# Last expert's weight pieces in two transfers each, and a final norm by token tile

**Profiler page.** One profiled execution on the slowest core, in us unless ns is written; L12 is line 12 of the kernel. 1 busy time (PEld: TensorE's weight loads), 2 busy tenths in 40 slices (PEclk: granted clock), 3 DMA queues, 4 the chain that ended last, 5 costly groups with the idle time before them and its releaser, 6 DMA issues.

```text
span 1338.7 us, 15035 instructions
## 1 busy us (share of the span) xinstructions
PE 1254.4 (94%) x6309; PEld 621.6 (46%) x6309; DVE 281.2 (21%) x686; ACT 146.7 (11%) x328; POOL 11.8 (1%) x39
## 2 busy tenths in 40 slices
PE   7999999899999999999999998899999899999986
PEld 6868887475854333433343333333333334333321
DVE  1143224321113112211121111112211121221111
ACT  2123323100310000000000000000000000000001
POOL 1000000000000000000000000000000000000000
PEclk9998999899999999999999999999999999999999
DMA  9972323236447999999999999999999999999995
GB/s 322 262 260 99 110 79 127 87 129 233 164 154 291 428 427 428 428 401 428 429 427 430 428 427 429 428 429 427 428 430 427 428 430 427 427 428 428 427 428 226
DMA packets 62114, 456.79 MB, mean 341 GB/s; under 512 B 5564, under 2 KB 16376, under 8 KB 37112
## 3 DMA queue, kind: packets, MB, share of 16 engines
q1 hardware_dynamic: 61400, 454.06, 83.3%
q0 software_dynamic: 672, 2.10, 0.4%
HBM read 455.10 MB, written 1.05 MB: 341 GB/s over the span
## 4 chain that ended last, share of the span: by engine, by line
PE 57%; DMA 40%; DVE 1%; ACT 1%; issue 1%; SPq 0%; DVEq 0%
DMA ring<-in_w_gu_dram 40%; PE ps L1197 23%; PE ps L825 14%; PE ps L832 8%; PE ps L1174 2%; PE ps L1190 2%; PE ps L985 1%; PE ps L1260 1%; PE ps L814 1%; PE ps L893 1%; PE ps L1281 0%; PE ps L1128 0%; PE ps L876 0%; PE ps L1110 0%; DMA r_x<-in_x_dram 0%
## 5 line engine op out<-in xcount | busy, mean ns | idle before, releaser
L1197 PE MATMUL ps<-ring,r_memT 128*64 128x512 f32 x1280 | 285.7, 595 | 38.3 <-DMA ring<-in_w_gu_dram 37.6
L1197 PE MATMUL ps<-ring,r_kx 128*64 128x512 f32 x1024 | 226.8, 595 | 0.8 <-DVE r_kx L1843 0.8
L1197 PEld LDWEIGHTS ps<-ring,r_memT 128*64 128x64 f32 x1280 | 89.2, 137 | 229.0 <-issue 158.2
L1197 PE MATMUL ps<-r_odd,r_memT 128*64 128x512 f32 x768 | 170.0, 594 | 13.0 <-DMA r_odd<-in_w_gu_dram 12.9
L1831 DVE TENSOR_SCALAR r_ga<-ps 128x512 f32<-128x512 f32 x32 | 22.1, 691 | 678.6 <-PE ps L1197 678.6
L825 PE MATMUL ps<-r_odd,ring 128*128 128x256 f32 x640 | 144.8, 386 | 0.0
L1197 PEld LDWEIGHTS ps<-ring,r_kx 128*64 128x64 f32 x1024 | 72.2, 137 | 153.3 <-issue 143.1
L825 PEld LDWEIGHTS ps<-r_odd,ring 128*128 128x128 f32 x640 | 123.0, 194 | 19.4 <-issue 2.5
L1197 PEld LDWEIGHTS ps<-r_odd,r_memT 128*64 128x64 f32 x768 | 54.3, 137 | 125.9 <-issue 98.0
L770 ACT ACTIVATE r_ga<-r_ga 128x512 f32<-128x512 f32 x32 | 20.1, 630 | 517.9 <-DVE r_ga L1831 517.9
L1174 PE MATMUL ps<-r_dm,r_x 128*128 128x128 f32 x512 | 65.5, 282 | 1.7 <-DVE r_dm L1761 1.7
(11 more groups left out here) (317 smaller groups left out, 730.4 us busy)
## 6 DMA issues: line engine op xcount, KB each, us to landing
ring<-in_w_gu_dram SPq DMA_DIRECT2D x80, 2048.0 KB, 25.5
ring<-in_w_down_dram SPq DMA_DIRECT2D x64, 2048.0 KB, 21.1
r_odd<-in_w_gu_dram SPq DMA_DIRECT2D x45, 2048.0 KB, 27.5
ring<-in_w_in_dram SPq DMA_DIRECT2D x8, 2048.0 KB, 12.5
r_odd<-in_w_gu_dram SPq DMA_DIRECT2D x6, 1024.0 KB, 9.0
ring<-in_w_k_x_dram SPq DMA_DIRECT2D x2, 2048.0 KB, 10.2
ring<-in_w_v_x_dram SPq DMA_DIRECT2D x2, 2048.0 KB, 7.7
ring<-in_w_o_mix_dram SPq DMA_DIRECT2D x2, 2048.0 KB, 8.3
```

Of the source, the lines that this page charges most:

```text
L1197: last = mm(ps[n * SLOTS:(n + 1) * SLOTS, bk, :], stationary_, moving(n), start=start, stop=stop, skip_group_check=True)
```

**Timings so far.**

| what | value |
|---|---|
| time, median of 3 runs (lowest to highest) | 1340.11 us (1338.27 to 1340.58) |
| profiled execution: its time, its span | 1340.44 us, 1338.7 us |
| TensorE matmuls busy | 1254.4 us (94% of the span) |
| VectorE, ScalarE busy | 281.2 us (21%), 146.7 us (11%) |
| bytes moved, mean rate | 456.79 MB, 341 GB/s |
| chain that ended last, by engine | PE 57%, DMA 40%, DVE 1%, ACT 1%, issue 1% |
| largest link of it | transfers of gate/up weights to the ring, 40% |

**Task.**

```python
def expert_block(args):                       # 32 experts, top 4 of them for each token
    xb, e = args
    gu = xb @ w_gu[e] + b_gu[e]               # w_gu[e] is 1024 x 2048
    g, u = gu[:, :D_FF], gu[:, D_FF:]
    g = jnp.minimum(g, SWIGLU_LIMIT)
    u = jnp.clip(u, -SWIGLU_LIMIT, SWIGLU_LIMIT)
    return ((u + 1.0) * (g * jax.nn.sigmoid(SWIGLU_ALPHA * g))) @ w_down[e] + b_down[e]
...
y = jnp.zeros((n_tok + 1, D), y_buf.dtype).at[buf_tok].add(y_buf * buf_w[:, None].astype(y_buf.dtype))
...
def rmsnorm(x, g):
    xf = x.astype(jnp.float32)
    y = xf * lax.rsqrt(jnp.mean(xf * xf, axis=-1, keepdims=True) + EPS)
    return (y * g.astype(jnp.float32)).astype(x.dtype)
return rmsnorm(x, g_final)                    # x already holds x + moe_ffn(...)
```

**Change tried.** The last three pieces of the last expert are issued as two transfers of 1 MB each, with a semaphore for the second half, and TensorE waits for that half only when it comes to its rows. The scatter signals after each token tile; for each tile ScalarE sums the squares and takes the root (scale 1/D and the eps as bias are now part of that activation), VectorE takes the reciprocal and scales in two halves of 512 columns, and each half is stored by itself. The square root table is loaded ahead of the last copy of an expert's output instead of behind it.

```diff
+            def last_others():
+
+                for j in range(HEADS, 6):
+                    s = eslot[EXPERT_PIECES[j]]
+                    sp.wait_ge(freed[s], NE - 1)
+                    n = 2 if j < 4 else 4
+                    dst = ring[:, s].rearrange("p (k n) -> p k n", k=n)
+                    src = gu_dram[NE - 1, j] if j < 4 else dn_dram[NE - 1, j - 4]
+                    sp.dma_start(dst[:, 0:n // 2], src[:, 0:n // 2]).then_inc(loaded[s], 16)
+                    sp.dma_start(dst[:, n // 2:n], src[:, n // 2:n]).then_inc(rest_loaded[j - HEADS], 16)
...
-            others(NE - 1)
+            last_others()
...
             for t in range(TT):
-                sp.wait_ge(out_ready, t + 1)
-                sp.dma_start(out[0, t * P:(t + 1) * P], x_tok[:, t]).then_inc(out_sem, 16)
-            sp.wait_ge(out_sem, 16 * TT)
+                for n in range(2):
+                    part = slice(n * 512, (n + 1) * 512)
+                    sp.wait_ge(out_ready, 2 * t + n + 1)
+                    sp.dma_start(out[0, t * P:(t + 1) * P, part], x_tok[:, t, part]).then_inc(out_sem, 16)
+            sp.wait_ge(out_sem, 16 * 2 * TT)
...
-            def block_steps(i):
+            def block_steps(i, last=False):
                 act.wait_ge(g_limited, i + 1)
                 nc.scalar.activation(sig, gact, ACT.Sigmoid, scale=1.702).then_inc(sig_done, 1)
                 act.wait_ge(pt_done, i + 1)
                 nc.scalar.activation(scat, ps[:, GBK, 0:T], ACT.Copy).then_inc(scat_ready, 1)
+                if last:
+                    square_root_table()
                 act.wait_ge(freed[eslot["dn1"]], i + 1)
                 nc.scalar.activation(y_slot, ps[:, ZBK, :], ACT.Copy).then_inc(yslot_ready, 1)
...
-            with act.Fori(1, NE) as i:
+            with act.Fori(1, NE - 1) as i:
                 block_steps(i)
+            block_steps(NE - 1, True)
...
-            square_root_table()
-            act.wait_ge(scattered, nblk)
+                square_root_table()
+            act.wait_ge(eps_ready, 1)
             for t in range(TT):
-                nc.scalar.activation(r_hT[:, t * D:(t + 1) * D],
-                                     ps[:, YB + 2 * t:YB + 2 * t + 2, :].rearrange("p b n -> p (b n)"), ACT.Square,
-                                     accum_out=ss[:, t:t + 1]).then_inc(fin_sq, 1)
-            act.wait_ge(fin_v, 1)
-            nc.scalar.activation(std[:, 0:2], msq[:, 0:2], ACT.Sqrt).then_inc(fin_std, 1)
+                act.wait_ge(scattered[t], nblk)
+                link(nc.scalar.activation(r_hT[:, t * D:(t + 1) * D],
+                                          ps[:, YB + 2 * t:YB + 2 * t + 2, :].rearrange("p b n -> p (b n)"), ACT.Square,
+                                          accum_out=ss[:, t:t + 1]))
+                nc.scalar.activation(std[:, t:t + 1], ss[:, t:t + 1], ACT.Sqrt, scale=1.0 / D,
+                                     bias=eps_col).then_inc(fin_std, 1)
...
-                last.then_inc(scattered, 1)
+                    last.then_inc(scattered[t], 1)
...
+            def second_half(j, i):
+
+                if is_block(i, NE - 1) and j >= HEADS:
+                    pe.wait_ge(rest_loaded[j - HEADS], 16)
...
                     for k in range(2):
+                        if k == 1:
+                            second_half(j, i)
...
                     for k in range(4):
+                        if k == 2:
+                            second_half(4 + j, i)
...
-            dve.wait_ge(fin_sq, 2)
             dve.wait_ge(gfin_loaded, 16)
-            V.tensor_scalar(msq[:, 0:2], ss[:, 0:2], 1.0 / D, EPS, ALU.mult, ALU.add).then_inc(fin_v, 1)
-            dve.wait_ge(fin_std, 1)
-            V.reciprocal(rstd[:, 0:2], std[:, 0:2]).then_inc(fin_v, 1)
-            dve.wait_ge(fin_v, 2)
             for t in range(TT):
-                V.scalar_tensor_tensor(out=x_tok[:, t], in0=ps[:, YB + 2 * t:YB + 2 * t + 2, :]
-                                       .rearrange("p b n -> p (b n)"), scalar=rstd[:, t:t + 1], in1=gfin,
-                                       op0=ALU.mult, op1=ALU.mult).then_inc(out_ready, 1)
+                dve.wait_ge(fin_std, t + 1)
+                V.reciprocal(rstd[:, t:t + 1], std[:, t:t + 1]).then_inc(fin_rstd, 1)
+                dve.wait_ge(fin_rstd, t + 1)
+                for n in range(2):
+                    part = slice(n * 512, (n + 1) * 512)
+                    V.scalar_tensor_tensor(out=x_tok[:, t, part], in0=ps[:, YB + 2 * t + n, :], scalar=rstd[:, t:t + 1],
+                                           in1=gfin[:, part], op0=ALU.mult, op1=ALU.mult).then_inc(out_ready, 1)
```

More of the change, by code:

```diff
@@ L208, in program @@
         iota_p = small(2)
+        eps_col = small(1)
         gain2 = small(C)
@@ L337, in program @@
         pt_done, scat_ready = sem("pt_done"), sem("scat_ready")
-        yslot_ready, scattered = sem("yslot_ready"), sem("scattered")
-        fin_sq, fin_v, fin_std = sem("fin_sq"), sem("fin_v"), sem("fin_std")
+        yslot_ready, scattered = sem("yslot_ready"), [sem(f"scattered{t}") for t in range(TT)]
+        rest_loaded = [sem(f"rest_loaded{j}") for j in range(6 - HEADS)]
+        eps_ready, fin_std, fin_rstd = sem("eps_ready"), sem("fin_std"), sem("fin_rstd")
         out_ready, out_sem = sem("out_ready"), sem("out_sem")
@@ L1884, in _ @@
             four_blocks(7)
+            V.memset(eps_col, EPS).then_inc(eps_ready, 1)
             dve.wait_ge(scat_ready, NE)
```

**After the run.** Change in run time: -0.23%.

| | before | changed kernel |
|---|---|---|
| time, median of 18 runs | 1340.66 us | 1337.59 us |
| ratio of the times (95% interval) | | 0.9977 (0.9967 to 0.9986) |
| profiled execution: time, span | 1340.44 us, 1338.7 us | 1337.03 us, 1335.3 us |
| third gate/up piece begins | 1307.22 us | 1307.59 us |
| down product begins, after that | 13.22 us | 11.53 us |

The change makes the kernel 0.23% faster: 0.0023 x 1340.66 = 3.1 us, 1.9 to 4.4 us by the interval. One of the 18 runs of the changed kernel took 1358.36 us, with a mean granted clock of 0.939 where the others had 0.989 or more, and the ratio leaves it out. Between the two traces the change acts in three places, and their differences add up: 1.69 + 1.39 + 0.69 = 3.77 us. Against that, the third gate/up piece of the changed kernel happened to begin 0.37 us later, which leaves the 3.4 us between the two spans.

The account below looks back on a forecast made before the run. Weight transfers were taken to pace nearly all of the expert stage, up to the last expert's fourth piece. Gains of 1.4, 1.7 and 0.4 us sum to 3.5: 1340.1 - 3.5 = 1336.6 us, range 1335.0 to 1338.9.

Parts of the forecast that it names:

- Step 1: Last expert's fourth gate/up piece: in two transfers, its first half comes earlier and the 1.47 us wait goes; gain 1.4 us.
- Step 2: Down product, last expert: the split second down piece's second half is needed only 1.8 us later, so nothing is given back.
- Step 3: Final norm after the last output copy: cut by token tile, it takes 5.6 us instead of 7.3; gain 1.7 us.
- Step 4: Last store, 256 KB instead of 512 KB: data takes 0.6 us less, 0.4 us counted as the four stores queue.
- The strongest way to the other side: Uneven half transfers, slow 2 KB row stores and two more ScalarE roots cost 1 us more than gained: 1341 us; slower 0.04.

**Why the prediction held.**

The forecast was 1336.6 us, 0.26% less; measured was 1337.59 us, 0.23% less than the 1340.66 us of the kernel before. The direction and the range (1335.0 to 1338.9 us) held. The gain is above the 0.2% that was called measurable, but its interval, 0.14 to 0.33%, reaches below it. Each mechanism was seen; the terms for the norm and for the stores missed by 0.3 us each, in opposite directions, and that the sum came out close is luck in part.

**The main cause.** The time comes down because the serial end of the kernel is shorter in two separate places. First, TensorE works on the first half of the last expert's fourth gate/up piece while the second half is still landing. Second, after the last output copy the norm runs by token tile and the last store is half as large. With the pieces split alone the kernel took 0.9980 of the time before (0.9969 to 0.9991), and the trace showed 1.41 us saved; with the norm and the stores alone the trace showed 2.11 us saved, 9.01 instead of 11.12 us from the copy of the last output to the end (ratio 0.9986, 0.9972 to 1.0001). With both, the two traces differ by 3.77 us there; the times differ by 3.1 us, with 1.9 to 4.4 by the interval.

**Step 1, the wait of 1.47 us for the fourth piece goes, 1.4 us gained: right in its mechanism, 1.41 to 1.69 us in size.** The piece started 5.13 us after the one before it and now starts 3.48 us after. That is the wait and 0.17 us more, as its first matmul now starts at 1311.07, ahead of the end of the last one of the third piece (1311.24). To the start of the down product it is 13.22 and 11.53 us, so 1.69 us gained. Four further kernels had this piece split and its second half awaited late, and gained 1.41, 1.45, 1.68 and 1.69 us. The size differs from run to run with the landing of the second half, which comes just about when it is wanted. The reason given holds too: with the same two transfers but a wait for both at the start, the distance was 13.15 us and the wait 1.41 us.

**Step 2, "nothing is given back", as the second half of the second down piece is wanted only 1.8 us later: right, and the step that was easiest to miss.** Neither profile shows matmuls waiting for down weights, so splitting the down pieces looks idle. With those pieces whole and only the fourth gate/up piece split, the down product took 8.32 us instead of 7.11, with 0.98 us of waiting in its middle: 1.21 of 1.45 us were lost again.

**Step 3, the norm by token tile gains 1.7 us: mis-sized, 1.39 us.** From the end of the output copy to the end of the last scaling it is 7.34 us before and 5.95 after, where 5.6 was forecast (the terms given for it add up to 5.5). The first root was to end 2.5 us after the copy and ended 2.72 us after it. Half of the scatter took 1.15 us and not 1.0, so that the first square began 1.28 us after the copy; and the root by tile took 0.29 us, where the joint root before took 0.20. VectorE was to need another 3.0 us after that and took 3.23. Half a scaling was put at 0.65 us; two take 1.41 us, as a tile scaled in two halves costs more than in one piece (1.28 us by itself before).

The joint root had no bias from memory, and the root by tile has one. The Trainium skill, page ScalarE: Activation LUTs, section What ACT_TABLE_LOAD costs, says that an operand of one value for each partition adds about 93 ns to an activation. The traces agree, with 0.20 us without and 0.29 us with it.

The forecast also left out that this term needs the table load to be moved. Before, the load of the square root table (1.28 us) ended just ahead of the scatter and cost nothing. With the load left behind the copy in the changed kernel, the first square began 0.47 us later, and the end came 9.48 instead of 9.04 us after the start of the copy. The same section of the Trainium skill gives about 1283 ns for the load alone. The 1.28 us of these traces agree.

**Step 4, the stores gain 0.4 us: mis-sized, 0.69 us.** From the end of the last scaling to the end it is 3.18 us before and 2.49 after; with two stores of 512 KB put back in the changed kernel it was 3.06. The forecast had lowered the 0.6 us of smaller payload to 0.4, as the four stores would queue behind each other. They hardly do: each is ready 0.66 us or more after the one before it, and each landed after 2.1 us, with 2.6 to 2.7 us for 512 KB. The Trainium skill, page DMA: Bandwidth & Descriptors, section Anatomy of one DMA, fits transfers issued by GpSimd with about 2.0 us plus bytes at 436 GB/s. As an estimate by that page 256 KB is 2.6 us and 512 KB 3.2 us. The difference, 0.6 us, agrees with the 0.5 to 0.6 us of these traces; the sum doesn't, as the stores here, which SyncE issued, took 0.5 to 0.6 us less than that in both sizes.

**The strongest way to the other side** (uneven half transfers, slow 2 KB rows, a longer ScalarE chain) did not come about. In the six kernels with the fourth piece in halves its second half was there 4.8 to 5.4 us after the third piece began, and the whole piece in the two others after 4.9 and 5.1 us. The stores with 2 KB rows each landed in 2.1 us, and the second root lay under VectorE's scaling.

By the traces the three gains are 1.69, 1.39 and 0.69 us against the forecast 1.4, 1.7 and 0.4, so 3.77 against 3.5 us. By the times it is 3.1 us, 0.4 less than forecast, and the other 0.55 us by which 1337.59 us lies above the forecast is that the kernel before came out at 1340.66 us in 18 runs and not at the 1340.11 us of the first three. What put a measurable gain in doubt was the size: 3.1 us is less than the spread of where the third piece of the last expert begins, 1305.05 to 1310.42 us in eight traces.

**What to carry to other kernels.**

When a stream of large transfers feeds the matmuls and the last one ends the kernel, the wait for it can be taken away at the end by splitting the transfer. (A split in the middle of the stream was not tried.) A later transfer may then have to be split too, even if it shows no wait: taking one wait away moved the next one into view here, and it cost 1.21 of the 1.45 us gained. Work that hides under another (here a table load under a scatter) may have to be moved when the work that covers it is cut in pieces; here that was worth 0.44 us. Judge changes of 1 to 3 us on a kernel of 1340 us by distances within the stretch that changed, not by single times.

**What the runs showed of the hardware.**

A kernel whose changed stretch took 1.65 us longer came out at 1336.68 us, below the changed kernel's median of 1337.59, and one with 0.57 us more at 1340.40 us. The third piece of the last expert began 5.4 us apart, from the earliest trace to the latest. In the latest of them it was itself waited for 2.04 us, where the other seven traces show 1.24 or 1.25.

Most of this spread is there before the first expert. VectorE's first instruction on an expert's gate values starts between 426.5 and 431.2 us in the eight traces, in the same order as that third piece, and from there to it the distance is 878.5 to 879.2 us in seven of them. The eighth, with the norm and the stores alone, took 880.6 us; its granted clock was 0.97 from 400 to 500 us, where the other seven had 1.00. From 100 to 200 us the clock was 0.95 in the two traces that began the experts latest, and 0.97 or 0.98 in the other six. In the runs of the changed kernel, too, the longer times go with the lower mean clock: 0.993 at 1334.17 us, 0.991 at 1337.56 us, 0.989 at 1339.10 us. Whether the clock is the cause of the spread was not tested.
